# Attention with four score banks and two transpose banks in place of three and three, and a fourth bank for query products

**Profiler page.** How to read it: one execution, slowest core, us unless ns; L and a number is a source line. 1 busy time by engine, 2 the same in 40 slices (tenths; PEclk the granted TensorE clock), 3 DMA queues, 4 the chain that set the end, 5 groups by cost and what they waited for, 6 DMA issues and landing times. The chain is left out here.

```text
span 3240.7 us, 38751 instructions
## 1 busy us (share of the span) xinstructions
PE 3174.6 (98%) x14558; PEld 2584.5 (80%) x14558; DVE 1893.6 (58%) x3053; ACT 1408.1 (43%) x2336; POOL 395.4 (12%) x627
## 2 busy tenths in 40 slices
PE   6999999999999999999999999999999999999998
PEld 4888788888888878888888877877666888888886
DVE  5562344465334487777444546656786787776443
ACT  4791232254333243333233376675576443333221
POOL 1111000012000200000010201111321200001011
PEclk8999999999999999999999999999999999999999
DMA  5564544356542323334762443455976432336652
GB/s 231 181 224 157 169 149 155 128 211 216 176 145 99 132 99 111 110 118 137 245 197 97 145 137 133 132 163 173 187 119 147 150 124 105 124 104 212 214 190 67
DMA packets 228521, 495.13 MB, mean 153 GB/s; under 512 B 21744, under 2 KB 84848, under 8 KB 226800
## 3 DMA queue, kind: packets, MB, share of 16 engines
q1 hardware_dynamic: 146688, 298.11, 29.3%
q0 software_dynamic: 81648, 194.55, 19.1%
HBM read 353.63 MB, written 138.94 MB: 152 GB/s over the span
## 5 line engine op out<-in xcount | busy, mean ns | idle before, releaser
L319 PE MATMUL p<-s_xh,s_wh 128*128 128x512 f32 x1936 | 768.9, 397 | 9.9 <-DVE s_tmp L476 5.4
L321 PE MATMUL p<-s_xh,s_wl 128*128 128x512 f32 x1936 | 756.8, 391 | 0.0
L320 PE MATMUL p<-s_xl,s_wh 128*128 128x512 f32 x1936 | 756.2, 391 | 0.0
L2273 PE MATMUL p<-s_xh,s_wh 128*128 128x512 f32 x1152 | 449.6, 390 | 1.5 <-DVE s_wl L2522 1.4
L2275 PE MATMUL p<-s_xh,s_wl 128*128 128x512 f32 x1152 | 448.3, 389 | 0.0
L2274 PE MATMUL p<-s_xl,s_wh 128*128 128x512 f32 x1152 | 448.2, 389 | 0.0
L319 PEld LDWEIGHTS p<-s_xh,s_wh 128*128 128x128 f32 x1936 | 365.1, 189 | 97.0 <-issue 11.1
L321 PEld LDWEIGHTS p<-s_xh,s_wl 128*128 128x128 f32 x1936 | 364.8, 188 | 77.2
L320 PEld LDWEIGHTS p<-s_xl,s_wh 128*128 128x128 f32 x1936 | 365.0, 189 | 74.8 <-issue 1.9
L278 DVE TENSOR_TENSOR s_wl<-s_ws,s_wh 128x1024 fp32r<-128x1024 f32 x143 | 176.9, 1248 | 209.3 <-ACT s_wh L271 208.9
L464 ACT ACTIVATE s_tmp<-p 128x512 f32<-128x512 f32 (+1 forms) x157 | 93.1, 593 | 428.8 <-PE p L321 340.8
(11 more groups left out here) (437 smaller groups left out, 5487.8 us busy)
## 6 DMA issues: line engine op xcount, KB each, us to landing
d_h<-s_fhl POOLq DMA_DIRECT2D x80, 512.0 KB, 3.0
s_ws<-i_Wf SPq DMA_DIRECT2D x48, 512.0 KB, 4.3
s_qb<-i_Wf SPq DMA_DIRECT2D x40, 512.0 KB, 4.2
s_qb<-i_Wf SPq DMA_DIRECT2D x80, 256.0 KB, 3.0
s_ws<-i_Wf SPq DMA_DIRECT2D x80, 256.0 KB, 2.8
s_aw<-i_adaT SPq DMA_DIRECT2D x32, 512.0 KB, 3.7
s_xh<-d_h POOLq DMA_DIRECT2D x16, 1024.0 KB, 12.1
s_xl<-d_h POOLq DMA_DIRECT2D x16, 1024.0 KB, 15.8
```

The costliest lines, as they stand in the source:

```text
L319: pe.matmul(o, wh, H[:, k, c:c + n], start=(k == 0), stop=False)
L320: pe.matmul(o, wh, L[:, k, c:c + n], start=False, stop=False)
L321: last = pe.matmul(o, wl, H[:, k, c:c + n], start=False, stop=(k == 7))
L2273: pe.matmul(o, wh[:, c], H[:, k, :], start=(start and k == 0), stop=False)
```

**Old kernel.**

- median of 3 runs: 3240.61 us (3238.15 to 3242.69)
- profiled execution, its own time: 3242.01 us
- its span in the profile: 3240.7 us
- mean granted TensorE clock: 0.992
- PE busy, share of span: 3174.6 us, 98%
- DVE: 1893.6 us, 58%
- ACT: 1408.1 us, 43%
- POOL: 395.4 us, 12%

**Reference program.**

```python
def banded_alibi_sink_attention(q, k, v, sink):      # q blocks of 128, keys of 3 blocks
    ...
    scores = jnp.einsum("bnqkgd,bnskd->bnkgqs", qb, kb)
    ...
    scores = jnp.where(valid[None, :, None, None], scores + alibi, NEG_INF)
    m = jnp.maximum(jnp.max(scores, axis=-1, keepdims=True), sink_l)
    p = jnp.exp(scores - m)
    denom = jnp.sum(p, axis=-1, keepdims=True) + jnp.exp(sink_l - m)
    o = jnp.einsum("bnkgqs,bnskd->bnqkgd", p / denom, vb)
...
    u, g_lru, q, k, v, z = jnp.split(proj, splits, axis=-1)
    uc = centred_depthwise_conv(u, conv_w[l], conv_b[l]).astype(jnp.float32)
    h_fwd = rg_lru(uc, ...); h_bwd = rg_lru(uc, ...)
    y_a = ((h_fwd + h_bwd) * jax.nn.gelu(g_lru.astype(jnp.float32))).astype(x.dtype)
    y_b = banded_alibi_sink_attention(q..., k..., v..., attn_sink[l])
    gates = jax.nn.sigmoid(z + b_gate[l]).reshape(bsz, s, N_BRANCH, D_MODEL)
    merged = gates[:, :, 0] * y_a + gates[:, :, 1] * y_b
    x = x + merged @ w_out[l]
```

**Change tried.** The jobs of the recurrence keep banks 0, 1 and 3 up to job 51; the last 22 (fourteen of the sixteen query products and eight gate products) go through banks 1, 3, 2 and 0. In the attention, scores go through banks 1 to 4 in place of 2 to 4, turned weights through banks 5 and 6 in place of 5, 6 and 1, and the attention's second job takes bank 0 in place of 1.

```diff
@@ stage5
-        jobs = plan_fill(items, [0, 1, 3], 2, parts, [k.n[1].x[7][1]])
+        fill_banks = [(0, 1, 3)[j % 3] for j in range(52)] + [(1, 3, 2, 0)[j % 4] for j in range(22)]
+        jobs = plan_fill(items, fill_banks, 2, parts, [k.n[1].x[7][1]])
@@ stage6
-        sc_free, turn_free, out_free = {b: bank_free[b] for b in (2, 3, 4)}, {b: bank_free[b] for b in (5, 6)}, bank_free[7]
+        sc_free, turn_free, out_free = {b: bank_free[b] for b in (1, 2, 3, 4)}, {b: bank_free[b] for b in (5, 6)}, bank_free[7]
 
         bank_free[2] = [biased.at(128)]
-        jobs = plan_fill(items, [0, 1] + [0] * 11 + [2, 0, 2], None, lambda which: [ready[which]], [])
-        turn_free[1] = bank_free[1]
-        turn_banks = (5, 6, 1)
+        jobs = plan_fill(items, [0] * 13 + [2, 0, 2], None, lambda which: [ready[which]], [])
+        turn_banks = (5, 6)
@@ scores_pe
-                b = 2 + i % 3
-                for t in (sc_free[b] if i < 3 else [biased.at(i - 2)]):
+                b = 1 + i % 4
+                for t in (sc_free[b] if i < 4 else [biased.at(i - 3)]):
@@ turn_pe
-                    for t in (turn_free[turn_banks[j]] if j < 3 else [copied.at(j - 2)]):
+                    for t in (turn_free[turn_banks[j]] if j < 2 else [copied.at(j - 1)]):
                         PEW.wait_ge(*t)
-                x = pe.transpose(B[turn_banks[j % 3]][:, i % 4 * 128:i % 4 * 128 + 128], PR[u % 3][:, a, c * 128:c * 128 + 128], ident[:])
+                x = pe.transpose(B[turn_banks[j % 2]][:, i % 4 * 128:i % 4 * 128 + 128], PR[u % 3][:, a, c * 128:c * 128 + 128], ident[:])
@@ turn_act
-                ac.activation(PT[u % 2].rearrange("p a c t -> p (a c t)")[:, 512 * i:512 * i + 512], B[turn_banks[j % 3]][:, :], ACT.Copy).then_inc(*copied.up())
+                ac.activation(PT[u % 2].rearrange("p a c t -> p (a c t)")[:, 512 * i:512 * i + 512], B[turn_banks[j % 2]][:, :], ACT.Copy).then_inc(*copied.up())
@@ scores_dve
-                dv.tensor_tensor_reduce(out=PR[u % 3][:, a, 0:n], in0=B[2 + i % 3][:, 0:n], in1=ADD[:, a0:a0 + n], scale=-slopes[c + a],
+                dv.tensor_tensor_reduce(out=PR[u % 3][:, a, 0:n], in0=B[1 + i % 4][:, 0:n], in1=ADD[:, a0:a0 + n], scale=-slopes[c + a],
@@ end of stage6
-        for b in (3, 4):
+        for b in (1, 3, 4):
             bank_free[b] = [biased.at(128)]
-        bank_free[1] = bank_free[5] = bank_free[6] = [copied.at(banks_before[n_units])]
+        bank_free[5] = bank_free[6] = [copied.at(banks_before[n_units])]
```

**Effect.** New time over old: 1.0017, so close to no change.

The changed kernel takes 3245.29 us (3243.06 to 3250.72, 19 runs) against 3240.49 us (3236.63 to 3245.12, 19 runs) before, a ratio of 1.0017 with a 95% interval of 1.0011 to 1.0024. By the medians it is 4.8 us slower, by the interval 3.6 to 7.8 us. The interval lies wholly on the slower side, and 3231 us were forecast.

A forecast was written before the change was run, and what follows sets the result against it. PE was taken to bound both stages; -5.5 -5 -9 +9 gave -10.5 us, less one shaved for work running into the next DVE wait, hence 3231 us, between 3223 and 3240, with chances 0.71 faster, 0.23 same, 0.06 slower.

The forecast's parts named there:

- PE bounds both stages: Recurrence and attention: PE is nearly always busy, so only what it waits for in order can be won or lost.
- Query products, -5.5 us: Recurrence: a fourth bank removes about 5.5 of 7.1 us that PE waits for DVE's bank-emptying subtraction before query products.
- Start of the attention, -5 us: First unit: the fourth score product's 2.9 us wait for a bank goes, with most of the slow stretch after it.
- the slow stretch that was to go with it: Attention's start: after the 2.9 us idle PE is granted 0.53 of its clock for 6 us, costing 2.8 us.
- Scores in the steady units, -9 us: Some 30 attention units: a fourth bank removes 11 us of score waits, except where DVE is late anyway: 9 us.
- Turned weights, +9 us: Attention: third transpose group newly waits 0.2 to 0.3 us for ACT's copy in 24 units, 6 us; 9 in all.
- more where ACT is still in its exponentials: Turned weights in the attention: added cost where ACT's exponentials delay the copies, bringing 6 us to 9 us in all.
- The way to the other side: Attention: ACT reaches the copies about 2 us late in ten units or more, costing 20 us and ending at 3250 us.

**Why the prediction was wrong.**

A unit is one block of 128 queries with 4 heads, 32 in all; the stretch from the first scores of unit 4 to those of unit 31 serves to compare the traces.

The main cause of the measured outcome: with two transpose banks in place of three, PE can no longer put down all twelve transposes of a unit before ACT has copied the first four. That alone cost 12.8 us (3254.34 us against 3241.54 when only this was done, 11 to 20 us by the interval), and the fourth score bank, added to it, gave back 6.9 us. That leaves the 5.9 us that the attention's part cost by itself (3247.43 us). The recurrence's fourth bank gave nothing that could be measured, and the whole change came to +4.8 us. What tips the exchange to a loss is four units (9, 15, 19 and 25) in which PE waits 1.9 to 2.0 us because ACT has other work queued ahead of the copies, two of them with a fallen clock after it: with the weights and the merged output moved behind the copies there, the kernel took 3238.76 us in place of 3245.66, level with the kernel before.

- **PE bounds both stages.** Right as far as busy time goes, but taken too far: each wait of PE that goes was counted as time won. In the recurrence the next wait, for another engine, took most of it.
- **Query products, -5.5 us.** Wrong, and the largest single miss. The waits for the banks went (5.4 to 0.7 us), but with this part alone the time was 3242.49 us against 3241.54, ratio 1.0002 (0.9993 to 1.0011). PE came to the last gate products sooner and there waited 3.5 us for ACT, whose sigmoids empty the gate banks, and the clock that no longer fell after the query waits (0.79 over 8 us, twice) fell there instead (0.57 over 8 us). In the trace 2.5 us were left of the gain at the attention's start, where DVE clears the key tiles only after a weight load has landed and been split. ACT's wait for that load was 1.8 us before and 1.9 with this part alone, but 3.6 in the changed kernel and 5.8 in a second trace of it, where the load took 7.7 and 10.0 us in place of 6.0. So in the changed kernel this stretch ended with a DMA and not with PE; why the load took longer is open.
- **Start of the attention, -5 us.** The idle went as forecast, but not the slow stretch that was to go with it. From the first scores of unit 0 to those of unit 1 it was 14.4 us before, 11.2 in the changed kernel and 12.3 in its second trace, so 3.2 and 2.1 us were won. The clock fell all the same, with an idle of 3.6 and 5.8 us ahead of the first score: 0.79 over 8 us in one trace (2281 to 2289 us) and 0.57 in the other (2278 to 2286 us), against 0.57 before (2281 to 2289 us). New waits of 0.8 us for ACT and 1.8 us for a query load came behind. Counted from a wait at about 2102 us that all traces share, the changed kernel began unit 4 by 4.0 and 0.3 us sooner than the kernel before, where this term and the one for the query products promised 10.5 together.
- **Scores in the steady units, -9 us.** The four products of a unit shrank from 1.6 to 1.2 us, so the waits for DVE went as forecast: comparing the kernels with three and with four score banks, both on two transpose banks, the ordinary units from 4 to 31 took 8.9 us less. But the whole stretch took 185.7 and 180.5 us, 5.2 us less, so the four long units gave 3.7 back. There PE comes to the transposes sooner while ACT's time is fixed by its own queue, so the gain turned into a longer wait, 1.9 to 2.0 us in place of 1.4 to 1.6, and after three of these the clock fell (0.79 over 8 us), after the shorter ones in none.
- **Turned weights, +9 us.** The right wait, and the term of the sum that was mis-sized: 12.8 us by the measured times, 13.6 us in units 4 to 31. An ordinary unit lost about 0.4 us, where 0.2 to 0.3 was worked out: its twelve transposes took 1.94 us in place of 1.47, although the wait recorded among them is 0.25 us (that the wait also breaks the overlap of one matmul with the next is argued, not shown). The ordinary units lost 8.8 us where 6 was forecast. The "more where ACT is still in its exponentials" was allowed 3 us in all and came to 4.8 in four units. The forecast went by one unit, in which ACT was idle for 0.56 us before the copies. A unit in which ACT came 2.2 us late could have been read from the same trace, four units earlier: the first transposes ran at 2338.64, the copies at 2340.82.
- **The way to the other side** named ACT coming late by about 2 us in ten units or more, for 3250 us. It was close to what happened: four units, 7.2 us between them with the clock, and the gains smaller than thought. But only in unit 19 do the exponentials make ACT that late. In the other three the next weights, a job's bank and the merged output stand ahead of the copies, and those the prediction didn't name.

"TensorE: Matmul & The Clock Gate" of the Trainium skill says in its Part 1 that where the clock changes depends on a phase that the kernel doesn't set, so one kernel differs from run to run. The traces bear this out in part. At the attention's start two traces of the changed kernel were granted 0.79 and 0.57 over 8 us. But behind the long waits both fell after the same two, those of units 9 and 19, and with the attention's part alone the clock fell after unit 25 as well.

"Perfetto Trace Analysis" of the Trainium skill says under "Optimization Strategy" that the same gap repeating on the engine that should be saturated can mean that there isn't enough SBUF or PSUM for the next tile. This case agrees: 24 such gaps, one in each unit of twelve transposes, came when a bank was taken away. The same page of the Trainium skill advises under "Matmul Optimizations" to use all 8 PSUM banks. The runs agree: with one bank left idle in the attention the kernel took 12.8 us more than before, and with that bank given to the scores 5.9 us more. They also show that the division counts, since the kernels before and after both use eight and differ by 4.8 us.

What stays open: the share of the clock in the loss was read from the profiles (two falls of 1.7 us at 0.79) and not isolated by a run. Counted over both stages, the clock not granted was 6.8 us in the trace of the kernel before and 8.5 and 10.2 us in the two of the changed kernel. The difference between +5.9 us for the attention's part and +4.8 us for the whole lies inside the intervals and was not resolved. ACT's altered order was not tried on the kernel before, so how much of its 6.9 us belongs to the changed kernel alone is argued from the trace, in which the kernel before has no wait for a copy at all and only 0.35 us for a job's bank in such a unit.

**What to carry to other kernels.**

A bank between two engines buys freedom from the consumer's queue, not only from the length of its operation. Before taking one away, look for the worst moment of the consumer, the unit in which it has most other work ahead, and not for the typical one. When a wait is removed on an in-order engine, follow that engine to its next wait and ask who ends it: if it is an engine or a transfer with its own timetable, the gain ends there.

**What the runs showed of the hardware.**

Idle times of PE as short as 1.9 us were followed by a fall of its clock from 2.4 to 1.2 GHz (a granted share of 0.50 from 2340 to 2343 us in the changed kernel), and such a fall costs about as much as the wait: 0.79 granted over the next 8 us is 1.7 us, and two units with it took 1.6 us more than two with the same wait of 2.0 us and none. It didn't come after every wait. Of the twelve of 1.9 to 2.0 us before transposes, in two traces of the changed kernel and one of the attention's part alone, seven were followed by it; of those of 1.4 to 1.6 us (four with three score banks on two transpose banks, one with ACT's altered order), none. One of 2.2 us, in unit 19 with all of ACT's other work after the copies, wasn't followed by it either, so the length of the wait alone doesn't decide. Two idles of 2.0 and 1.4 us close together before the last gate products went with 0.57 over 8 us (changed kernel, 2216 to 2224 us), and two of 2.1 and 1.9 us at the same place with 0.79 (ACT's order altered at the long waits). So an engine that is busy for 98% of the span can still lose twice by one wait, and a wait cut from 2.0 to 1.4 us may be worth more than 0.6 us; no run separates the two.
